# Alternating 512-column and 256-column products in the wide gate and up tiles

### What is the reference?

```python
def swiglu(h, w1, w3, w2):
    return (jax.nn.silu(h @ w1) * (h @ w3)) @ w2      # h: 256 x 1024, w1, w3: 1024 x 2816

h = rms_norm(x, ffn1_norm[l])
x = x + FFN_RESIDUAL_WEIGHT * swiglu(h, ffn1_w1[l], ffn1_w3[l], ffn1_w2[l])
...
h = rms_norm(x, ffn2_norm[l])
x = x + FFN_RESIDUAL_WEIGHT * swiglu(h, ffn2_w1[l], ffn2_w3[l], ffn2_w2[l])
```

### What was edited?

In a wide tile, the loop over the eight parts of the rows issues the 512-column product and the 256-column product of a part one behind the other. Before, one loop issued the eight 512-column products and a second one the eight 256-column products. The flag that ends an accumulation group is now on the last 256-column product alone.

```diff
                 for k in range(KD):
                     pe.matmul(bank[:, GU_BANK, :], w_cols(slot, k)[0], hT_both[:, k, :, :].rearrange("p j l -> p (j l)"),
-                              start=k == 0, stop=k == KD - 1, skip_group_check=True)
-                for k in range(KD):
+                              start=k == 0, stop=False, skip_group_check=True)
                     last = pe.matmul(bank[:, GU_BANK, SEQ:], w_cols(slot, k)[1], hT_hi[:, k, :], start=False,
                                      stop=k == KD - 1, skip_group_check=True)
                 last.then_inc(up_done if kind else gate_done, 1)
```

### What does the profiler show before the change?

One profiled execution on the slowest core, in us unless ns is written; L12 is line 12 of the kernel. 1 busy time (PEld: TensorE's weight loads), 2 busy tenths in 40 slices (PEclk: granted clock), 3 DMA queues, 4 the chain that ended last, 5 costly groups with the idle time before them and its releaser, 6 DMA issues.

```text
span 533.5 us, 8948 instructions
## 1 busy us (share of the span) xinstructions
PE 524.2 (98%) x3085; PEld 456.2 (86%) x3085; DVE 451.9 (85%) x717; ACT 375.6 (70%) x639; POOL 60.6 (11%) x102
## 2 busy tenths in 40 slices
PE   8999999999999999999999999999999999999995
PEld 6998888888889879998888788899888888888894
DVE  6898999999999884877788756779899999999975
ACT  6866677667677574767997864676577776776754
POOL 1002000000000300442532102000000000000015
PEclk9999999999999999999999999999999999999999
DMA  9877656587565546567635254427655676555602
GB/s 266 313 237 246 181 177 213 177 255 236 177 215 179 178 115 208 161 214 250 238 118 199 79 165 152 158 80 238 215 186 169 218 236 218 173 167 168 219 2 79
DMA packets 69965, 99.68 MB, mean 187 GB/s; under 512 B 1941, under 2 KB 55393, under 8 KB 69938
## 3 DMA queue, kind: packets, MB, share of 16 engines
q1 hardware_dynamic: 68336, 94.48, 54.7%
q0 software_dynamic: 1456, 4.59, 2.6%
q10 hardware_dynamic: 146, 0.27, 0.1%
HBM read 98.27 MB, written 1.06 MB: 186 GB/s over the span
## 4 chain that ended last, share of the span: by engine, by line
PE 87%; ACT 5%; DMA 3%; DVE 2%; issue 1%; SPq 1%; POOL 0%; POOLq 0%; ACTq 0%; DVEq 0%
PE bank L2093 22%; PE bank L2119 15%; PE bank L1946 12%; PE bank L2096 11%; PE bank L1948 11%; PE bank L1947 11%; DMA raw<-in_w_in 2%; ACT decay L1110 1%; ACT w_hi L724 1%; PE bank L2199 1%; DMA x<-in_x 1%; SPq L448 1%; ACT xbc L1128 1%; PE bank L2388 1%; DVE w_lo L1286 0%
## 5 line engine op out<-in xcount | busy, mean ns | idle before, releaser
L1286 DVE TENSOR_TENSOR w_lo<-raw,w_hi 128x1024 fp32r<-128x1024 f32 x126 | 153.8, 1224 | 30.6 <-ACT w_hi L724 30.2
L724 ACT ACTIVATE w_hi<-raw 128x1024 fp32r<-128x1024 f32 x126 | 130.5, 1052 | 14.3 <-PE bank L1948 10.2
L2093 PE MATMUL bank<-hT_both,w_hi 128*128 128x512 f32 x512 | 127.7, 391 | 0.1
L2093 PEld LDWEIGHTS bank<-hT_both,w_hi 128*128 128x128 f32 x512 | 93.8, 188 | 22.5 <-issue 3.1
L2096 PEld LDWEIGHTS bank<-hT_both,w_lo 128*128 128x128 f32 x512 | 69.8, 190 | 5.1
L2096 PE MATMUL bank<-hT_both,w_lo 128*128 128x256 f32 x512 | 71.4, 282 | 0.0
L909 ACT ACTIVATE conv_acc<-bank 128x512 f32<-128x512 f32 x64 | 38.4, 599 | 42.4 <-PE bank L2096 42.4
L1946 PE MATMUL bank<-w_hi,hT_both 128*128 128x512 f32 (+1 forms) x176 | 66.0, 375 | 1.3 <-DVE hT_both L1381 0.9
L1946 PE MATMUL bank<-hT_both,w_hi 128*128 128x256 f32 x224 | 63.8, 285 | 0.0
L1948 PE MATMUL bank<-w_hi,hT_both 128*128 128x512 f32 (+1 forms) x176 | 63.6, 361 | 0.0
L1947 PE MATMUL bank<-w_lo,hT_both 128*128 128x512 f32 (+1 forms) x176 | 63.5, 361 | 0.0
(11 more groups left out here) (308 smaller groups left out, 962.1 us busy)
## 6 DMA issues: line engine op xcount, KB each, us to landing
raw<-in_ffn_w SPq DMA_DIRECT2D x54, 1024.0 KB, 5.4
raw<-in_w_in SPq DMA_DIRECT2D x16, 1024.0 KB, 5.6
kv_tok<-in_ffn_w SPq DMA_DIRECT2D x10, 1024.0 KB, 6.0
raw<-in_w_out SPq DMA_DIRECT2D x6, 1024.0 KB, 4.9
x<-in_x SPq DMA_DIRECT2D x4, 256.0 KB, 3.9
kv_tok<-in_ffn_w SPq DMA_DIRECT2D x4, 256.0 KB, 5.0
z_silu<-in_ffn_w SPq DMA_DIRECT2D x4, 256.0 KB, 5.4
norm_w<-cs_heads POOLq DMA_DIRECT2D x2, 512.0 KB, 6.0
```

The lines of the kernel that those rows point to most:

```text
L724: act.activation(by_tile(dst) if columns else dst, src, ACT.Copy).then_inc(hi_ready, 1)
L1286: dve.tensor_tensor(lo, src, hi, ALU.subtract).then_inc(half_ready, 1)
L2093: pe.matmul(bank[:, GU_BANK, :], w_cols(slot, k)[0], hT_both[:, k, :, :].rearrange("p j l -> p (j l)"), start=k == 0, stop=k == KD - 1, sk ...
```

### What were the times without the change?

| what | value |
|---|---|
| time, median of three runs | 535.39 us (535.15 to 535.5) |
| span of the profiled execution, first to last instruction | 533.5 us |
| mean granted TensorE clock, as a share of full speed | 0.998 |
| TensorE matmuls busy | 524.2 us, 98% of the span |
| TensorE weight loads busy | 456.2 us, 86% |
| VectorE busy | 451.9 us, 85% |
| ScalarE busy | 375.6 us, 70% |
| chain that ended last: TensorE's share | 87% |

### What was expected?

TensorE, busy 98% of the span, was taken to bound the kernel. A pair stays at 0.228 + 0.119 = 0.347 us, 512 pairs at 177.5 us, so change 0: 535.4 us, range 532.6 to 537.6 us.

### Did it help?

The edit hardly moved the run time (+0.33%).

The changed kernel takes 537.06 us (median of 5 runs, 536.83 to 537.53) against 535.30 us (535.15 to 535.5): a ratio of 1.0033, 95% interval 1.0022 to 1.0044, 1.76 us slower. The profiled execution took 536.83 us, with a span of 535.0 us; the mean granted TensorE clock was 0.998 in both kernels' profiles.

A forecast was written before the change was run, and what follows sets the result against it.

The forecast's parts named there:

- likeliest case: Whole kernel: change 0, within perhaps 1.5 us, so 535.4 us; within 0.2% of before had a chance of 0.54.
- TensorE bounds this stretch: Wide tiles' two matmul lines: TensorE busy 98% of the span, so start-to-start changes reach the end almost undiminished.
- No product, weight load or wait is added: Wide tiles: the change removes no product, weight load or wait; the bank's copy still waits for the last 256-column product.
- Both passages cost what their neighbours cost: Wide tiles' width changes: 0.22 us wide to narrow, 0.12 back, like their neighbours, so a pair stays at 0.347 us.
- The slower side named: Wide tiles' 512 pairs: a passage costing some 6 ns per pair would add 3.1 us, 538.5 us; slower had chance 0.22.
- The faster side: Wide tiles: a weight load not quite hidden behind narrow products returns up to 5 ns a pair, 2.6 us: 532.8 us; chance 0.24.

### Why was the prediction right on its range and wrong on its likeliest case?

**The cause.** The alternation slowed the kernel by 0.33% because 47 of the 64 changed tiles fall into a slow cadence, in which a pair of a 512- and a 256-column product takes 353.3 ns; before, a settled pair took 347, and the other 17 tiles take 346 to 348. Behind narrow products a wide one takes longer than in a settled run (235.2 ns from start to start in the mean over all tiles, against 229.2 before), and the narrow ones give back only 2.2 ns of that. With the down projection's products between the tiles counted in, a tile costs 28.1 ns more, and 64 of them 1.80 us; 1.76 us was measured.

**The range and the likeliest case.** The prediction's own sum was no change, within 1.5 us, and the measured 1.76 us lies just outside it. The range up to 537.6 us held 537.06 because it was set wider than that sum, not by a step that was worked out; a kernel slower by over 0.2% had been given a chance of 0.22. (512 pairs of 0.347 us are 177.7 us, not the 177.5 written there; nothing hangs on it.)

**TensorE bounds this stretch, so a change in the distance of products reaches the end undiminished: right.** The two lines keep 22% and 11% of the chain that ended last, no idle time appears before them, and the 1.80 us added up from starts is the measured difference within its interval.

**No product, weight load or wait is added: right.** There are 3,085 products and as many loads in both traces.

**"Both passages cost what their neighbours cost": this step failed.** A passage is a change of width from one product to the next. The prediction read the distance at the change itself, 0.22 us from wide to narrow and 0.12 from narrow to wide, and both were as they seemed. But the cost of going from narrow to wide stands in the wide products behind. The profile of the kernel before had it: behind each narrow run the down projection's products were 233, 236, 228, 233 and 231 ns apart, and only then 226. That is some 27 ns over settled (five times 226.7) at every tile, visible in the timeline as five rows 0.23 us apart where the tile's own wide products are 0.227. The prediction stopped at the first of them; they have the same 512 columns as the tile's own. When the low weights' products were made 512 columns wide too, so that no narrow one was left, the down projection's first five took 1,134 ns in place of 1,165, with the same operands.

**The slower side named, 6 ns more a pair by a price on each change of width, 538.5 us, had the right sign and too large a size.** A pair in the tiles cost 3.8 ns more. That the wide product alone grew by 6.0 ns is a coincidence, and a price on each change is not the mechanism: with two wide and two narrow products in turn a tile has eight changes in place of two, and the kernel was no slower.

**The faster side, a narrow product that returns up to 5 ns when it stands among wide ones, came in part.** The narrow products started 2.2 ns closer to the next start (116.8 against 119.0), which the wide ones outweighed. The reason given, a weight load not quite hidden in a run of narrow products, isn't shown by any run.

**What it was not.** With the narrow product added into the other half of the bank, the distances stayed at 234.8 and 116.8 ns, so it isn't the PSUM columns. With all products 256 wide, and weights, moving data and columns alternating as before, they were 120.0 ns apart, so it isn't the alternation of operands. The granted clock was 0.998 before and after, so it isn't the clock.

**What a count of changes doesn't give.** With four wide and four narrow in turn the kernel took 536.3 us against 535.68 (ratio 1.0011), a tile with its down products 14.4 ns more; with two and two, which has more changes of width, 535.47 us (0.9995) and 1.0 ns more, though its wide products were 234.0 ns apart: the narrow ones, at 115.6, gave nearly all back, and the down projection settled sooner. In the full alternation the 47 tiles in the cadence of 353.3 ns a pair cost 1.93 us more than the same tiles before, down products included, and the 17 at 346 to 348 cost 0.13 us less. So the loss is set by the cadence that an order of widths falls into. Which one a tile enters goes with its place in the step: of the second and fourth tiles, settled before, 30 of 32 are in the slow one, and of the first and third 17 of 32. What in TensorE makes the cadences, and what picks one, stays open.

**Beside the Trainium skill.** The Trainium skill's page "TensorE: Matmul & The Clock Gate", section "Back-to-back issue gap", gives the distance of isolated products at the full clock as the columns / 2.4 + 2.5 ns, so from a product's own width alone; an estimate from it is 216 and 109 ns. The products here are not isolated, each has a weight load beside it, and this trace has 227 and 120 ns settled, and up to 241 for a wide product among narrow ones; the measurement decides. The Trainium skill's page "Perfetto Trace Analysis", section "Tensor Engine Instruction (MATMUL, LD_WEIGHTS)", says that the end of a product in a trace is estimated from its size and not observed. The rows agree in part: every length in these stretches is the distance to the next start plus 160 to 165 ns, so starts are what to read; but with that distance the length of equal products varies (387 to 491 ns for the tile's 512 columns before), so it doesn't come from the size alone.

### What carries over to other kernels?

Price a change in the order of matmuls from several products behind each change of shape, in start-to-start distances, not from the one at the change: here the stream took about five wide products to settle. Where products of two widths are needed, measure the order: here blocks of eight and pairs cost the same, blocks of four 0.11% more, and one by one 0.33% more. Compare products of one shape across the whole trace; a few ns between two lines that should be equal are worth following up.

### What did the runs show that was not expected?

- A TensorE stream of one width settles here to a steady distance in the mean, 226.7 ns for 512 columns and 120.0 for 256, and a disturbance dies out over about five wide products, as 233, 236, 228, 233, 231.
- The same form comes at the head of a tile without any change of width: in the kernel of wide products alone, the first two tiles of each step took 3,701 and 3,663 ns, the others 3,627. In the first it follows a gap (276 ns or more to the second start, in 15 of 16 steps); in the second no such gap stands ahead of it.
- Alternating widths have two cadences that last to the end of a tile, 353.3 ns a pair (repeating every three pairs) and about 347, with the same instructions in both.
- A single time misled: the kernel of wide products alone took 589.21 us, which had been forecast (589.3) for a down projection that is slow for its own operands or its neighbours' writes, while its down projection ran at the 227 ns that had been forecast with 587.2.
